# A new order for the first tiles of a hybrid attention and convolution block on eight cores

### What does this kernel compute?

```python
hn = rmsnorm(h, norm_in[layer])
proj = jnp.einsum('bsd,de->bse', hn, w_in[layer])          # (B,S,IN_PROJ_WIDTH)
q, k, v, g_attn, cb, cc, cx, g_conv = jnp.split(proj, split_idx, axis=-1)
attn = gqa_attention(q, k, v, q_norm[layer], k_norm[layer], tables) * jax.nn.silu(g_attn)
conv = short_conv(cb, cc, cx, conv_w[layer], conv_b[layer]) * jax.nn.silu(g_conv)
mixed = jnp.concatenate([attn, conv], axis=-1)             # (B,S,MIX_WIDTH)
h = h + jnp.einsum('bse,ed->bsd', mixed, w_out[layer])
...
return rmsnorm(h, norm_final)
```

### Which lines change?

The front's lists get a new order for the first tiles; the tail of the last output tile changes too.

- The halo tile moves from place 4 to place 6, its load ahead of tile 4. The first two convolution slots move from behind places 4 and 5 to places 3 and 4.
- TensorE transposes three tiles before the first K/V quarter; the quarters are taken in another order; a K/V projection follows each tile's transposes, with a convolution slot in between.
- VectorE copies the gain row out of PSUM, which ScalarE did, and scales a tile before it copies the one before. ScalarE squares and copies in turn. The first two pairs of K are squared, normalised and rotated earlier.
- GpSimd issues the K/V weight quarters as x tiles 0, 1 and 2 land (before: all four after tile 1), and the convolution weights earlier. The loads of x wait for other weight quarters.
- When K/V weights are replaced by those with the gain, each quarter waits for the quarter's last reader instead of for the whole projection.
- The filling of the first and of the last attention block moves by a few halves of a slot.
- In the last output tile the final gain is multiplied before the root is there; VectorE and ScalarE then scale two quarters each (before: VectorE all four).

```diff
-HALO = 4
+HALO = 6
...
-S1_COUNT = {4: 1, 5: 1, 17: 2, 18: 2, 19: 2}
+S1_COUNT = {3: 1, 4: 1, 17: 2, 18: 2, 19: 2}
...
-S1_HALO = {5: 0, 23: 1}
+S1_HALO = {7: 0, 23: 1}
...
-        return 0 if s == 0 else min(n, 3 + s)
+        return min(n, s + 1) if s else 0
...
-FIRST_HALVES = 7
+FIRST_HALVES = 6
...
+                if f == 4:
+                    sp.wait_ge(d_wkv[1], 16)
                 if f == 5:
-                    sp.wait_ge(d_wkv[1], 16)
-                if f == 6:
-                    sp.wait_ge(d_wkv[3], 16)
+                    sp.wait_ge(d_wkv[2], 16)
+                if f == 7:
+                    wait_x(sp, 5)
...
+                    if t == NOT - 1 and kc in (3, 7, 11):
+                        ins.then_inc(s_kq, 1)
...
             gain_rows()
             front_transposes(0)
             front_transposes(1)
+            front_transposes(2)
             kv_project(1, (0,))
-            front_transposes(2)
             kv_project(2, (0,))
-            kv_project(1, (1,))
-            kv_project(2, (1,))
-            kv_project(3, (0, 1))
             front_transposes(3)
+            kv_project(3, (0,))
             for i in range(1, 4):
+                kv_project(i, (1,))
+            kv_project(4, (0, 1))
+            for i in range(1, 5):
                 kv_project(i, (2,))
-            kv_project(4, (0, 1, 2))
-            front_transposes(4)
             for i in range(1, 5):
                 kv_project(i, (3,))
-            for f in range(4, NFR):
+            front_transposes(4)
+            conv_project(0, range(KC))
+            kv_project(5)
+            front_transposes(5)
+            conv_project(1, range(KC))
+            pe.wait_ge(v_ht, 6)
+            k_transposes(0, 5)
+            kv_project(6)
+            pe.wait_ge(a_kt, 1)
+            front_transposes(6)
+            front_transposes(7)
+            kv_project(7)
+            for f in range(7, NFR):
...
             front_square(0)
-            for b in range(4):
-                act.wait_ge(s_gb, b + 1)
-                act.copy(out=GB[:, b * 512:(b + 1) * 512], in_=PS[:, b, :]).then_inc(a_gb, 1)
-            front_square(1)
-            front_square(2)
-            front_copy(0)
-            for f in range(NFR):
+            for f in range(3):
+                front_square(f + 1)
+                front_copy(f)
+            for f in range(2, NFR):
...
                 if f < NOT:
                     front_copy(f + 1)
-                if f >= 3 and f % 2 == 1:
+                for i in {2: (4,), 3: (5, 6), 4: (7, 8), 5: (), 6: (9,)}.get(f, ()):
+                    front_square(i)
+                if f in (2, 4):
+                    v_copy(f // 2 - 1)
+                    k_squares(f // 2 - 1)
+                if f >= 7 and f % 2 == 1:
                     v_copy((f - 3) // 2)
                     k_squares((f - 3) // 2)
...
+            for b in range(4):
+                dve.wait_ge(s_gb, b + 1)
+                ch(dve.tensor_copy(out=GB[:, b * 512:(b + 1) * 512], in_=PS[:, b, :]))
+            ch_wait()
             front_ms(0)
             front_scale(0)
-            front_copy(0)
-            front_ms(1)
-            front_scale(1)
-            for f in range(NFR):
+            for f in range(1, 4):
+                front_ms(f)
+                front_scale(f)
+                front_copy(f - 1)
+            for f in range(2, NFR):
+                if f < 4:
+                    front_copy(f + 1)
...
+            wait_x(pool, 0)
+            load_wkv(0)
             front_pow(0)
             wait_x(pool, 1)
-            for c in range(4):
-                pool.dma_start(out=WKV[:, 4 * c:4 * c + 4, :].rearrange("p k c -> p (k c)"),
-                               in_=wkv_d[c]).then_inc(d_wkv[c], 16)
+            load_wkv(1)
             front_pow(1)
-            for f in range(NFR):
+            wait_x(pool, 2)
+            load_wkv(2)
+            load_wkv(3)
+            front_pow(2)
+            front_pow(3)
+            load_conv(0)
+            for f in range(2, NFR):
...
-            for db in range(4):
+            for db in (0, 1):
                 c = slice(db * 512, (db + 1) * 512)
-                dve.scalar_tensor_tensor(out=xo[:, c], in0=xo[:, c], scalar=RL[:, 7:8], in1=GFIN[:, c],
-                                         op0=ALU.mult, op1=ALU.mult).then_inc(v_yo, 1)
+                dve.tensor_scalar(out=xo[:, c], in0=xo[:, c], scalar1=RL[:, 7:8], scalar2=None,
+                                  op0=ALU.mult).then_inc(v_yo, 1)
```

More of the change, by code:

```diff
@@ L297, in build_program @@
         s_kv = sem("pe_kv")
+        s_kq = sem("pe_kv_quarter")
         s_kt = sem("pe_k_tr")
@@ L322, in build_program @@
         s_gb = sem("pe_gain_rows")
-        a_gb = sem("act_gain_rows")
         a_warm = sem("act_table")
@@ L346, in build_program @@
         v_yo = sem("dve_yo")
+        v_xg = sem("dve_out_gain")
+        a_yo = sem("act_yo")
         v_ch = sem("dve_chain")
@@ L416, in _ @@
             sp.dma_start(out=IDF, in_=ident_d).then_inc(d_id, 16)
-            for f in range(5):
+            for f in range(4):
                 load_x(f)
+            load_x(HALO)
             for dst, src in ((GQ[:, :], gq_d), (GK, gk_d), (CONVW, convw_d), (CONVB, convb_d)):
                 sp.dma_start(out=dst, in_=src).then_inc(d_const, 16)
+            load_tabk(0)
             sp.dma_start(out=GCOL, in_=gcol_d).then_inc(d_gcol, 16)
-            for f in range(5, NFR):
+            for f in range(4, NFR):
+                if f == HALO:
+                    continue
                 if f == NOT + 1:
@@ L429, in _ @@
                 load_x(f)
-                if f == 6:
-                    load_tabk(0)
                 if f == 7:
@@ L452, in _ @@
             t = NOT - 1
-            for db in range(4):
+            for db in (0, 2, 1, 3):
                 c = slice(db * 512, (db + 1) * 512)
-                sp.wait_ge(v_yo, t + db + 1)
+                if db < 2:
+                    sp.wait_ge(v_yo, t + db + 1)
+                else:
+                    sp.wait_ge(a_yo, db - 1)
                 sp.dma_start(out=y[t * 128:(t + 1) * 128, c], in_=XO[t % 3][:, c]).then_inc(d_y[t % 3], 16)
@@ L671, in _ @@
                         pe.wait_ge(v_halo, S1_HALO[f - 1] + 1)
-                    if f >= 6 and f % 2 == 0:
+                    if f % 2 == 0:
                         pe.wait_ge(a_kt, (f - 6) // 2 + 1)
                     front_transposes(f + 1)
-                if f > 4 and f != NOT + 1:
+                if f > 7 and f != NOT + 1:
                     kv_project(f)
-                if f >= 5 and f % 2 == 1:
+                if f % 2 == 1:
                     pe.wait_ge(v_ht, min(f + 2, NOT + 1))
@@ L717, in _ @@
             for k in range(NBLK):
+                first = 0 if k else 8
                 for s in range(NST):
@@ L726, in _ @@
                         scores(e + 1)
-                    for hq in range(max(fill_upto(k, s), 0 if k else FIRST_HALVES), fill_upto(k, s + 1)):
+                    for hq in range(max(fill_upto(k, s), first if e else FIRST_HALVES),
+                                    max(fill_upto(k, s + 1), first)):
                         fill(k, *divmod(hq, 8))
@@ L859, in _ @@
                     conv_evict(n)
+                if f == 5:
+                    kt_copy(0, 5)
                 if f < NOT:
                     front_copy(f + 1)
-                if f >= 3 and f % 2 == 1:
+                for i in {2: (4,), 3: (5, 6), 4: (7, 8), 5: (), 6: (9,)}.get(f, ()):
[4 more added lines that the diff above has]
+                if f >= 7 and f % 2 == 1:
                     v_copy((f - 3) // 2)
                     k_squares((f - 3) // 2)
-                if f + 3 <= NOT:
+                if 7 <= f <= NOT - 3:
                     front_square(f + 3)
@@ L917, in _ @@
                                func=AF.Square, accum_out=RL[:, db:db + 1]).then_inc(a_osq, 1)
+            act.wait_ge(p_opow, NOT)
+            act.wait_ge(v_xg, 4)
+            for db in (2, 3):
+                c = slice(db * 512, (db + 1) * 512)
+                act.activation(out=XO[(NOT - 1) % 3][:, c], in_=XO[(NOT - 1) % 3][:, c], func=AF.Copy,
+                               scale=RL[:, 7:8]).then_inc(a_yo, 1)
         @block.vector
@@ L949, in front_scale @@
                     dve.wait_ge(s_tr, f - 1)
-                if f == 0:
-                    dve.wait_ge(a_gb, 4)
                 dve.scalar_tensor_tensor(out=HNB[f % 2][0:n, :], in0=x_buf(f)[0:n, :],
@@ L965, in wkv_gain @@
                     dve.wait_ge(d_gcol, 16)
+                if c < 3:
+                    dve.wait_ge(s_kq, c + 1)
+                else:
                     dve.wait_ge(s_kv, NOT)
@@ L1131, in _ @@
             dve.tensor_copy(out=IDENT[:, :], in_=IDF).then_inc(v_id, 1)
+            for b in range(4):
+                dve.wait_ge(s_gb, b + 1)
+                ch(dve.tensor_copy(out=GB[:, b * 512:(b + 1) * 512], in_=PS[:, b, :]))
+            ch_wait()
```

(58 more changed lines are left out.)

### Where does the old version spend its time?

The page is one execution under the profiler, slowest core; times in us unless marked ns, Lnnn a source line. Parts: engine busy times, 40 slices in busy tenths (PEclk is TensorE's granted clock), DMA queues, the critical chain, the costliest instruction groups (busy, mean ns, idle before and its releaser), DMA issues.

```text
span 1550.0 us, 34955 instructions; the slowest of 8 cores (1539.2 to 1550.0 us)
## 1 busy us (share of the span) xinstructions
PE 1497.8 (97%) x13457; PEld 960.2 (62%) x13696; DVE 547.9 (35%) x1179; ACT 806.5 (52%) x1167; POOL 122.3 (8%) x188
## 2 busy tenths in 40 slices
PE   5899999999999999999999999999999999999997
PEld 3445444666676776777767777677776776444443
DVE  4576435413322243223322242123421333233333
ACT  4553453455666566666666666656666567111111
POOL 1111122000000000000000100000000011000000
PEclk9999999999999999999999999999999999999999
DMA  9778988012011211201201421120120138344332
GB/s 213 211 197 191 257 205 203 20 22 47 10 22 24 54 22 22 49 10 41 48 9 22 78 54 22 22 49 11 41 49 9 22 61 163 132 156 163 149 150 109
DMA packets 30437, 129.39 MB, mean 83 GB/s; under 512 B 3762, under 2 KB 6210, under 8 KB 21570
## 3 DMA queue, kind: packets, MB, share of 16 engines
q0 software_dynamic: 12096, 44.05, 17.0%
q1 hardware_dynamic: 18180, 83.09, 15.6%
HBM read 154.39 MB, written 16.78 MB: 110 GB/s over the span
## 4 chain that ended last, share of the span: by engine, by line
PE 92%; DMA 3%; DVE 2%; issue 2%; ACT 0%; POOL 0%; DVEq 0%; SPq 0%; POOLq 0%; ACTq 0%
PE PS L559 27%; PE PS L592 15%; PE PS L534 15%; PE PS L744 14%; PE PS L579 14%; PE PS L505 5%; DMA MIX<-wkv 2%; DMA MIX<-x_own 2%; DVE MIX L952 1%; PE PS L471 1%; PE PS L528 0%; PE PS L521 0%; PE PS L566 0%; DVE MIX L968 0%; ACT PG L889 0%
## 5 line engine op out<-in xcount | busy, mean ns | idle before, releaser
L889 ACT ACTIVATE PG<-PS,SMALL 128x1024 bf16<-128x1024 f32 x512 | 570.1, 1114 | 374.7 <-PE PS L579 374.1
L559 PE MATMUL PS<-HN,WR 128*128 128x512 bf16 x1751 | 438.9, 379 | 2.5
L592 PE MATMUL PS<-V,PG 128*128 128x129 bf16 x4096 | 316.7, 220 | 1.9 <-ACT PG L889 1.8
L592 PEld LDWEIGHTS PS<-V,PG 128*128 128x128 bf16 x4096 | 267.1, 98 | 80.2 <-issue 3.8
L559 PEld LDWEIGHTS PS<-HN,WR 128*128 128x128 bf16 x1792 | 171.4, 98 | 191.9
L534 PEld LDWEIGHTS PS<-WQA,HN 128*128 128x128 bf16 x4096 | 245.9, 98 | 44.6
L534 PE MATMUL PS<-WQA,HN 128*128 128x128 bf16 x4096 | 264.6, 219 | 0.0
L744 PE MATMUL PS<-HN,MIX 128*128 128x512 bf16 x754 | 175.0, 379 | 0.7
L579 PE MATMUL PS<-OGQ,KT 128*128 128x512 bf16 x435 | 135.7, 379 | 4.0
L579 PE MATMUL PS<-QT,KT 128*128 128x512 bf16 x433 | 135.1, 379 | 4.2
L744 PEld LDWEIGHTS PS<-HN,MIX 128*128 128x128 bf16 x768 | 75.1, 98 | 90.6
(11 more groups left out here) (136 smaller groups left out, 1189.5 us busy)
## 6 DMA issues: line engine op xcount, KB each, us to landing
WR<-wcv POOLq DMA_DIRECT2D x28, 512.0 KB, 5.2
MIX<-x_oth SPq DMA_DIRECT2D x11, 1024.0 KB, 10.4
MIX<-x_own SPq DMA_DIRECT2D x10, 1024.0 KB, 8.7
WQA<-x_own SPq DMA_DIRECT2D x10, 1024.0 KB, 6.8
TAB<-tabq SPq DMA_DIRECT2D x32, 256.0 KB, 3.1
PG<-x_own SPq DMA_DIRECT2D x6, 1024.0 KB, 4.8
HN<-wout POOLq DMA_DIRECT2D x12, 512.0 KB, 11.7
WR<-x_own SPq DMA_DIRECT2D x6, 1024.0 KB, 4.8
```

The lines of the kernel that those rows point to most:

```text
L559: ins = pe.matmul(out=PS[:, conv_bank(n), :], lhsT=WC[w_home(wi)][:, kc, :], rhs=HN[:, b, kc, :], start=(kc == 0), stop=(kc == KC - 1))
L592: ins = pe.matmul(out=PS[:, 4 + qt // 2, (qt % 2) * 256:(qt % 2) * 256 + 129], lhsT=PT[e % 3][:, i, qt * 128:(qt + 1) * 128], rhs=V1[:, h ...
L889: act.activation(out=PT[e % 3], in_=PS[:, 2 * (e % 2):2 * (e % 2) + 2, :], func=AF.Exp, bias=NEGB, scale=1.0).then_inc(a_ex, 1)
```

### How fast was the old version?

| what | value |
|---|---|
| median of 3 runs | 1548.23 us (1547.62 to 1742.54) |
| the profiled execution | 1551.53 us |
| its span, slowest core (core 0) | 1550.0 us |
| spans of the eight cores | 1539.2 to 1550.0 us |
| TensorE matmul busy | 1497.8 us, 97% |
| ScalarE busy | 806.5 us, 52% |
| VectorE busy | 547.9 us, 35% |
| GpSimd busy | 122.3 us, 8% |

### What did the forecast say?

TensorE was taken to bound the kernel, starving in the opening. Savings of 1 + 1 + 5 + 0.7, stated as about 7.5 us of 1548.2, gave 1540.7 us, range 1534 to 1547.

### Did it help?

The kernel now needs 1.0% more time.

The changed kernel takes 1564.5 us (median; 1564.28 us the fastest run), the kernel before 1548.5 us in the same measurement: ratio 1.0105, 95% interval 1.0082 to 1.0128. The prediction was 1540.7 us, between 1534 and 1547. Tiles are numbered by their place in the front's list, the halo included: tile 6 is now the halo, and tile 7 holds x tile 6.

A forecast was written before the change was run, and what follows sets the result against it.

The forecast's parts named there:

- the late tile: Front, 5.45 us wait before transposes at 54.66 us for a late x tile: earlier loads and convolution slots save 5 us.
- the reload of the weights: Behind the front, reloading the weights stays bound by its transfer, so its 2.6 us wait stays.
- The first wait: Opening, TensorE's first wait for a scaled tile: the gain row's four copies leave ScalarE's path, saving 1 us.
- The next two waits: Opening, the following two transpose waits: they shrink but largely become waiting for K/V weights, saving 1 us.
- The tail: Last output tile: gain multiplied earlier, two engines share the scalings (2.74 us before), four DMA issues still follow; saves 0.7 us.
- its way to the other side: Fourth tile's transposes, before the first convolution slot: x contending with convolution weights causes a 5.45 us wait, giving 1553 us.

### Why was the prediction wrong?

**The main cause.** The new order made TensorE wait at tiles 6 to 9 of the front, where the kernel before kept it full (tiles are numbered by their place in the front's list; tile 6 is the halo). In the 25 us from 60 us on TensorE was busy 23.0 us at full clock before; in the changed kernel it is busy 16.1 of the 30 us from 60 us on, 10 of them at a granted clock of 0.50; on the profiled core idle time of 14.3 us lies there. Ahead of it nothing was lost: the slowest core ends the projection of the sixth tile of x at 65.4 us, against 70.0 us before, of which some 2.3 us are halo work and a tile's transposes that the changed kernel still has to do. On every core three waits stand there that were not there before: 7.0 to 7.1 us for VectorE's copy of the transposed halo, 1.6 to 2.0 us for ScalarE's copy of tile 7, 3.7 to 3.8 us for the halo's product. The first and the third are set by what stands ahead of the needed instruction in a list: the K squares of the second pair of tiles stood behind the squares of tiles 7 and 8 on ScalarE, and the halo's copy, 0.16 us long, behind the scaling of tile 7, 3 us of norm and rotation and a convolution product on VectorE; the taking out of the halo's product stood behind a V copy, K squares and the square of tile 10. The second is the time of the copy itself (1.01 us) and of its start, which no product covers any more.

Moving only these places in the two engines' lists, with all work kept, took the kernel from 1564.5 us to 1561.4 us (the halo's copy), 1556.7 us (the K squares and the halo's results too) and 1554.7 us (the whole second K pair early); one convolution slot put where TensorE still waited gave 1551.3 us. That is 13.2 of the 16.0 us that the change cost. With the load of x tile 6 issued 14 us earlier and nothing else changed the kernel took 1564.8 and 1566.0 us in two executions and the wait stayed at 7.05 us, so late x was not the cause there.

**The step that failed.** The prediction went through the waits of the old trace and asked how much of each the change closes: "No matrix work is added or dropped, so the change is worth what it closes of these waits, and some of the tail." That puts the waits that a new order opens at nothing, without a reason; they came to 14.3 us of idle time on the profiled core. The stretch behind the late tile, whose only wait of over 1 us in the old trace was one of 1.78 us before the reload of the weights, was not gone through, though the diff rewrote all lists there: it took the convolution slot and the second K pair out of their old places and put the halo's narrow tile where nothing covers the way from transposes through copies to the next product. (The forecast's terms, 1 + 1 + 5 + 0.7 us, add up to 7.7 us, not 7.5; nothing hangs on that.)

**The first wait, 1 us: right.** The first transposes start at 14.4 to 15.4 us on the eight cores instead of 15.5 to 16.5 us; VectorE copies the gain row before the first square is done.

**The next two waits, 1 us: wrong in kind.** They were to shrink and to turn into waiting for the K/V weights, whose transfers are saturated. The transposes of the fourth tile do come some 4 us earlier (30.1 us against 34.6 us on the slowest cores). But no wait for a weight quarter stands in the changed trace: on seven cores TensorE does the last 56 products of the first four K/V projections in 12.25 us without a gap, and on the eighth in 13.30 us. What took the place of the two waits (4.38 and 1.10 us) are, on the profiled core, waits for VectorE's copies of the tile before, 2.28, 3.10 and 1.05 us: VectorE now scales the next tile, 2.35 us, before it copies. It is the kind of wait that makes up the main loss, though this one was not taken away alone. The four projections end at 43.15 us in the mean of the eight cores, against 44.83 us; 0.5 us of that are the halo's transposes, which now come later, so 1.2 us are left for this term and the first together, where 2 us were forecast.

**The late tile, 5 us: wrong.** The wait of 5.45 us was read off the slowest core; on the others it was under 1 to 5.1 us. And it was not closed but moved from the sixth tile of x to the fifth: in the mean of the eight cores TensorE waited 2.8 us ahead of the sixth before, and waits 2.9 us ahead of the fifth now. In the kernel before ScalarE took up the fifth tile of x at 36.6 us on that core without waiting; in the changed kernel it is idle 8.72 us for it, until 41.0 us on the profiled core. The load went out earlier (26.0 us against 27.3 us), so it was the transfer that took longer, with the weight quarters and the first convolution weights on their way at the same time (that these hold it up is likely and was not tried alone). TensorE then waits 1.7 to 4.7 us ahead of that tile's transposes, which stand before the first convolution slot, though on the profiled core that slot's weights had landed by about 40 us. The prediction had named this as its way to the other side, a wait of 5.45 us ahead of these transposes and 1553 us; it came true in kind, shorter, and cost the expected gain rather than the 16 us.

**The reload of the weights: wrong, small.** It was to keep its wait of 2.6 us; on the profiled core the wait is 0.2 us. The other cores had none over 1 us before, and two have one of 1.3 and 1.4 us now, so little hangs on it; it was not tried whether the quarter-wise wait or the later arrival of TensorE does it.

**The tail, 0.7 us: wrong.** The scalings shrank from 2.74 to 1.34 us and the last issue ends 0.46 us earlier, but from the last addition to the end it takes 10.04 to 10.13 us instead of 9.73 to 9.79 us. The landing of the stores ends the kernel, and it got 0.8 us longer (4.65 us behind the last issue instead of 3.9 us) as they were issued more closely. That contention among the four is the reason is likely, and was not tested.

**The clock.** Idle costs twice: behind the wait of 7.06 us tile 7's K/V projection, from 77.3 us on, took 6.16 us against 3.4 to 3.6 us; the granted clock is 0.50 from 70 to 80 us, that is 1.2 instead of 2.4 GHz. The Trainium skill ("TensorE: Matmul & The Clock Gate", section "What's actually happening") says that 1.2 GHz is the idle state and that activity releases it; the trace agrees: the granted clock is 0.50 behind the wait and 0.98 from 83 to 90 us, behind the projection. The same page of the Trainium skill (section "Architectural detail: the array is 16× 32×32, not 1× 128×128") says that ScalarE and VectorE take their queues strictly in order; the trace agrees: VectorE sat idle 5.98 us for K squares though the square that the next entry of its list needed had been done since 61.3 us.

**What stays open.** The last 3 us against the kernel before. At 1551.3 us TensorE still waits 1.2 to 1.6 us ahead of tile 7's transposes and 1.6 to 2.0 us ahead of its projection, which takes 5.0 to 6.6 us, and the fifth tile of x is still late (2.7 to 4.3 us of waiting); none of these was taken away alone.

### What carries over to other kernels?

Before a reordering is costed by the waits that it closes, follow each list from the consumer's next need back through every engine: at each step, what stands ahead of the needed instruction, and when does that become ready? A copy of 0.16 us stood here behind 4 us of norm, rotation and product that nobody waited for yet; moving it ahead of them took 3.7 us off TensorE's wait (7.06 to 3.33 us) and 3.1 us off the kernel. Moving a filler product earlier can open a gap where it stood, as it did here behind the halo's projection (1.9 us, closed by a slot put there); and a wait read off the slowest core of eight is the largest of eight, not the usual one.

### What did the runs show of the hardware that was not expected?

- The clock fell in stretches without a long wait. With the second K pair early, tile 7's projection came behind waits of 0.98 and 1.57 us with only transposes between, and still took 5.30 us instead of 3.62 us, at a granted clock of 0.67. On another core of the same execution nearly the same waits, 0.97 and 1.57 us, left it at 3.61 us: the waits alone did not settle the clock.
- Four stores of 256 KB issued within 1.80 us were landed 4.65 us after the last issue; issued within 2.32 us, 3.9 us after it. With the last issue 0.46 us earlier the kernel ended 0.3 us later, both counted from the last addition, on all eight cores.
